# A hybrid decoder layer on one core: 512-column convolution taps, and the mean, variance and affine steps of the convolution's layer norm moved in the tile order

## Chip, core and metric

The kernel is one program on one NeuronCore of a Trainium2 chip. The time is the device time of one execution in microseconds (us). Five sequencers work side by side and wait for each other through semaphores: PE (TensorE, matmuls), ACT (ScalarE), DVE (VectorE), POOL (GpSimd) and SP (SyncE, which here only issues DMAs).

## What is computed

One layer over 592 tokens (16 meta tokens, 512 prompt tokens, 8 sequences of 8 sample tokens), in fp32. One wide projection `x @ w_in` feeds an attention branch, a convolution branch and two gates. The part that the change touches:

```
u_ext = jnp.concatenate([zeros or state_conv, u], axis=1)
c = depthwise_conv(u_ext, w_dw, b_dw)                     # 31 taps, 1024 channels
c_br = (silu(layer_norm(c, ln_conv_g, ln_conv_b)) * silu(zc)) @ w_conv_out
mixed = gate[..., 0, :] * a_br + gate[..., 1, :] * c_br
y = layer_norm(DEEPNORM_ALPHA * x + mixed @ w_o, ln_post_g, ln_post_b)
```

## The kernel before

**The stream of weight tiles.** PE runs one long stream of weight tiles, numbered n. Tiles 5 to 84 are 128-column pieces of `w_in`. Each is scaled by a power of two found from its norm, and split into an fp16 high part (`whi16`) and an fp16 low part (`wlo16`). `one_tile` waits for the low part (`lo_ready`), runs 96 matmuls (L1790), and then `sum_squares(n + 2)`: a one-column matmul (L1801) that sums the squares of tile n + 2, and only behind it the tile counts as used (`block_used`). Around the change stand tiles 74 to 76 (the last silu gate path, `zc`), 77 to 84 (`N_G2` is 77, the late merge gate), and block 85 (`N_BR`), the first of the branch products in fp32r (L2155, then L1775).

**What ACT does for each tile n**, in this order: `next_hi(n)` makes the two halves of tile n + 1's high part (L939, L940, four instructions). `tile_done(n)` first squares tile n + 2 and copies the sum to bf16 (L922, L925), then waits for `block_used` of tile n, and takes the norm from PE (L929). Then the tile's result is taken out of PSUM (L1211 and L1212 for `zc`, L1249 for the late gate). For tiles 81 and 82 the squaring inside `tile_done` is left out, since it was already done: they are in `squared_ahead`, and at j = 4 and 5 (j = n - 77) the loop calls `square(n + 2)` straight behind `next_hi`:

```
squared_ahead = (N_IQ, N_ZA, N_G2 + 4, N_G2 + 5)
...
if n + 2 < N_BR and n not in squared_ahead:
    square(n + 2)
act.wait_ge(block_used, n + 1)
```

**What POOL does for tile n**: it finds the scale from the norm (L802, L805, which ACT's next high part waits for), subtracts for the low part (L810, twice), finds the back scale (L814, L817). In its loop over tiles up to 76 it also adds up the convolution's chunks (`sum_conv(k)`, L858 and L859, at the tile that `sum_after` names) and makes silu of `zc` (`silu_zc`, L848 and L849) one tile behind.

**The convolution** is on DVE, in a loop of 8 chunks of 128 channels, one chunk every three tiles. Each of 31 taps is two passes of 256 prompt columns (L1608, L1611) and one of 64 sample columns (L1614), accumulated in PSUM.

**Its layer norm** runs over channels, that is over partitions and chunks, so both sums over partitions are matmuls with a matrix of ones. The mean's (L2136) stand after tile 76 and wait for POOL's sums (`conv_summed`) and for ACT's copy of the last 94 convolution rows out of the same PSUM banks (`tail_ready`, L1230). DVE then subtracts the mean and sums squares (L1622 to L1646) and raises `sq_ready`. The variance's (L2142) stand after tile 80. Behind them: DVE adds epsilon (L1649), ACT takes the root (L1274), DVE the reciprocal (L1652) and then, for each chunk, the product with it (L1656, L1657). ACT's `normed(k)` is the affine step and tanh of chunk k (L1239, L1241, L1245), DVE's `branch_input(k)` follows. After tile 84 ACT and DVE split all 16 chunks into high and low parts (L1287, L1666), which block 85 reads, and POOL makes the blocks' low parts (L778).

Of the kernel before, what the change touches and what calls it, by code (L numbers as in the profile page):

```python
# [22 lines left out]
ALU = mybir.AluOpType  # L23
ACT = mybir.ActivationFunctionType
# [7 lines left out]
SEQ = 512  # L32
META = 16
LP = SEQ + META
DB = 8
DS = 8
# [6 lines left out]
CW = 31  # L43
TAIL = CW - 1
# [33 lines left out]
EXT = TAIL + LP  # L78
# [3 lines left out]
N_KV, N_IK, N_IQ, N_Q, N_GT, N_ZA, N_CU, N_Z2, N_G2, N_BR, N_WO = 0, 4, 5, 13, 21, 45, 47, 71, 77, 85, 101  # L82
# [8 lines left out]
CHUNKS = 8  # L91
CU_STEP = 3
N_TAIL = N_G2 - 2
# [61 lines left out]
def build(nc, x_prompt, x_sample, cache_k, cache_v, cache_idx_k, state_conv, page_table,  # L155
# [86 lines left out]
    u_tail = at("u_tail", [P, DC], F32, R0 + 27584)  # L242
# [57 lines left out]
    with ExitStack() as ctx:  # L300
        ps_t = ctx.enter_context(nc.psum_tensor("ps", [P, 8 * 512], F32))
        ps = ps_t[:, :].rearrange("p (b n) -> p b n", b=8)
# [96 lines left out]
        tail_out = sem("tail_out")  # L399
# [367 lines left out]
        def _(pool):  # L767
# [92 lines left out]

            sum_after = {N_CU + CU_STEP * k + (9 if k < CHUNKS - 1 else 8): k for k in range(1, CHUNKS)}
            def silu(n):
                path, j = kind_at(n)
                if path == "za":
# [4 lines left out]
            for n in range(N_ZA, N_G2):  # L871
                split_scaled(n + 1, 0.5)
                if n in sum_after:
                    sum_conv(sum_after[n])
                if n == N_CU + CU_STEP * (CHUNKS - 1) + 8:
                    pool.sem_inc(conv_summed, 1)
                if n > N_ZA:
                    silu(n - 1)
# [19 lines left out]
        def _(act):  # L898
# [44 lines left out]
            def tile_done(n):  # L943
# [4 lines that stand above are left out]
                if n + 2 < N_BR:  # L948
                    take_norm(n + 2)
                act.wait_ge(scale_step, scale_at(n, BACK_AT))  # L950
# [69 lines left out]
            def next_hi(n):  # L1020
                scaled_hi(n + 1)
# [192 lines left out]
            for n in range(N_ZA, N_G2):  # L1214
                if n > N_ZA:
                    next_hi(n)
                tile_done(n)
                path, j = kind_at(n)
                b = (n - N_ZA) % 2
                if path == "za":  # L1220
                    take_za(j, b, back(n))
                elif path == "ga":
                    take_ga(j, b, back(n))
                elif path == "gb":
                    take_gb(j, b, back(n))
                else:
                    take_zc(j, b, back(n))
                if n == N_TAIL:
                    act.wait_ge(tail_out, 1)
                    nc.scalar.activation(u_tail[0:TAIL + DB * DS, :].rearrange("p (h c) -> p h c", h=2),  # L1230
                                         ps[0:TAIL + DB * DS, 6:8, :], ACT.Copy).then_inc(tail_ready, 1)

            def normed(j):

# [20 lines left out]
            for j in range(N_BR - N_G2):  # L1255
                n = N_G2 + j
                if n + 1 < N_BR:
                    next_hi(n)
                else:
                    split_hi(n + 1, (n + 1) % 2, LANDED[n + 1])  # L1260
                if j in (4, 5):
                    square(n + 2)
                for k in {4: (0, 1), 5: (2, 3, 4), 6: (5, 6, 7)}.get(j, ()):
                    normed(k)
                b = j % 2
                if j >= 2:

                    act.wait_ge(gate_stored[b], (GT1 + j) // 2 * 16)
                if j < N_BR - N_G2 - 1:
                    tile_done(n)  # L1270
                    take_late_gate(j)
                if j == 3:
                    act.wait_ge(std_in, 1)
                    nc.scalar.activation(c_rstd[:, OUTT], c_sum[:, OUTT], ACT.Sqrt).then_inc(std_ready, 1)  # L1274
                    act.wait_ge(tail_stored, 16 * (1 + DB))
# [47 lines left out]
        def _(dve):  # L1323
# [243 lines left out]


            TAPS = 4
            PER = TAPS + 3 * CW  # L1570
            H0 = SEQ // 2
            with dve.Fori(0, 8) as j:
                row = U[:, ds(j, 1), :].rearrange("p a w -> p (a w)")
                new = sample_cols(U, j)
                t = zc[:, ds(j, 1), :].rearrange("p a w -> p (a w)")
                acc_p = [ps[:, 4, 0:H0], ps[:, 5, 0:H0]]
                accs = ps[:, 4, H0:H0 + DB * DS].rearrange("p (b t) -> p b t", b=DB)
                tail = tailT[:, ds(j, 1), :].rearrange("p a w -> p (a w)")
                dve.wait_ge(tile_taken, N_CU + 2 - C_OF + 2 + j * CU_STEP)
                nc.vector.scalar_tensor_tensor(row[:, TAIL:EXT], t[:, 0:LP], 1.0, row[:, TAIL:EXT], ALU.add, ALU.mult  # L1580
                                               ).then_inc(conv_step, 1)
                nc.vector.scalar_tensor_tensor(new[:, :, TAIL:], t[:, LP:TOK].rearrange("p (b t) -> p b t", b=DB),
                                               1.0, new[:, :, TAIL:], ALU.add, ALU.mult).then_inc(conv_step, 1)
                dve.wait_ge(conv_step, 2 + j * PER)
                nc.vector.tensor_copy(tail[:, 0:TAIL], row[:, EXT - TAIL:EXT]).then_inc(conv_step, 1)
                nc.vector.tensor_copy(tail[:, TAIL:].rearrange("p (b t) -> p b t", b=DB), new[:, :, TAIL:]
                                      ).then_inc(conv_step, 1)
                dve.wait_ge(conv_step, TAPS + j * PER)
                dve.sem_inc(tailT_ready, 1)
                for k in range(CW):  # L1590

                    w = dwT[:, ds(j, 1), k:k + 1].rearrange("p a k -> p (a k)")
                    out_p = acc_p if k < CW - 1 else [row[:, EXT - 2 * H0:EXT - H0], row[:, EXT - H0:EXT]]
                    in_p = [row[:, META + k:META + k + H0], row[:, META + k + H0:LP + k]]
                    out_s = accs if k < CW - 1 else new[:, :, TAIL:]
                    if k == 0:
                        bd = dwT[:, ds(j, 1), CW:CW + 1].rearrange("p a k -> p (a k)")
                        nc.vector.tensor_scalar(out_p[0], in_p[0], w, bd, ALU.mult, ALU.add
                                                ).then_inc(conv_step, 1)
                        nc.vector.tensor_scalar(out_p[1], in_p[1], w, bd, ALU.mult, ALU.add  # L1600
                                                ).then_inc(conv_step, 1)
                        nc.vector.tensor_scalar(out_s, new[:, :, 0:DS], w, bd, ALU.mult, ALU.add
                                                ).then_inc(conv_step, 1)
                    else:

                        before = TAPS + 3 * (k - 1)
                        dve.wait_ge(conv_step, before + (1 if k < CW - 1 else 2) + j * PER)
                        nc.vector.scalar_tensor_tensor(out_p[0], in_p[0], w, acc_p[0],  # L1608
                                                       ALU.mult, ALU.add).then_inc(conv_step, 1)
                        dve.wait_ge(conv_step, before + 2 + j * PER)  # L1610
                        nc.vector.scalar_tensor_tensor(out_p[1], in_p[1], w, acc_p[1],  # L1611
                                                       ALU.mult, ALU.add).then_inc(conv_step, 1)
                        dve.wait_ge(conv_step, before + 3 + j * PER)
                        nc.vector.scalar_tensor_tensor(out_s, new[:, :, k:k + DS], w, accs, ALU.mult, ALU.add  # L1614
                                                       ).then_inc(conv_step, 1)
                dve.wait_ge(conv_step, PER + j * PER)
                dve.sem_inc(conv_done, 1)
# [114 lines left out]
        def _(pe):  # L1732
# [86 lines left out]
            def tiles(n0, count, **cols):  # L1819

                turns = count // 4
                if turns:
                    with pe.Fori(0, turns) as i:
                        tile_pair(n0, i * 2, **cols)
                        tile_pair(n0 + 2, i * 2, **cols)
                if count % 4:
                    tile_pair(n0 + 4 * turns, 0, **cols)
# [300 lines left out]
                ins = nc.tensor.transpose(ps[0:TAIL + DB * DS, 6 + j // 4, (j % 4) * P:(j % 4 + 1) * P],  # L2128
                                          tailT[:, j, :], ident)
            ins.then_inc(tail_out, 1)  # L2130
            tiles(N_TAIL, N_G2 - N_TAIL)

            pe.wait_ge(conv_summed, 1)
            pe.wait_ge(tail_ready, 1)
# [1 line left out]
                ins = mm(ps[:, 6 + half, 0:OUTH], ones[:, :], c_sum[:, META + half * OUTH:META + (half + 1) * OUTH],  # L2136
                         start=True, stop=True)
            ins.then_inc(mean_out, 1)
            tiles(N_G2, 4)
            pe.wait_ge(sq_ready, 1)  # L2140
            for half in range(2):
                ins = mm(ps[:, 4 + half, 0:OUTH], ones[:, :], c_sum[:, META + half * OUTH:META + (half + 1) * OUTH],  # L2142
                         start=True, stop=True)
            ins.then_inc(var_out, 1)
            tiles(N_G2 + 4, 2)
            one_tile(N_BR - 2, 0)
            one_tile(N_BR - 2, 1, each=slice_used)
# [83 lines left out]
```

## Time and profile before

| | |
|---|---|
| median of 3 runs | 1528.71 us (1527.58 to 1528.84) |
| profiled execution: time, span | 1528.4 us, 1526.6 us |
| granted TensorE clock, mean | 0.997 of full speed |
| PE busy | 1506.0 us |
| ACT, DVE, POOL busy | 805.4, 695.9, 661.8 us |

The profile is of one execution. Times in its rows count from the span's start. "Idle before" names whoever released an engine that had waited.

### The profile page before, as it was taken

How to read it: one execution, taken by the hardware profiler on the slowest of the kernel's cores; microseconds unless marked ns; L12 is line 12 of the kernel's file. 1: busy time of each engine (PE TensorE's matmuls, PEld its weight loads, DVE VectorE, ACT ScalarE, POOL GpSimd, SP SyncE). 2: the span in 40 equal slices, each digit the busy share in tenths (PEclk: the TensorE clock that was granted, in tenths of full speed). 3: DMA queues.
4: the chain of work that ended last, by engine and by line, in shares of the span. 5: the costliest groups of instructions: out<-in, count | busy, mean ns of one | idle time of the engine just before them, and what ended most of it. 6: DMA issues, size and time to landing. Idle time of an engine off the chain costs nothing.

```text
span 1526.6 us, 29147 instructions
## 1 busy us (share of the span) xinstructions
PE 1506.0 (99%) x11016; PEld 1219.1 (80%) x11016; DVE 695.9 (46%) x1683; ACT 805.4 (53%) x1094; POOL 661.8 (43%) x585
## 2 busy tenths in 40 slices
PE   9999999999999999999999999999999999999997
PEld 9955677777777777777777777877799999888885
DVE  4245777852331010128888888145542222111028
ACT  5798755666665565666665566666931111221120
POOL 5254423423332434455555555774443333333340
PEclk9999999999999999999999999999999999999999
DMA  7334343323234555633333333334354343732213
GB/s 265 84 92 112 88 120 84 91 86 93 85 106 130 148 163 143 188 84 84 84 88 102 88 84 84 85 106 116 92 153 144 113 144 114 268 101 82 82 59 124
DMA packets 246587, 173.96 MB, mean 114 GB/s; under 512 B 10450, under 2 KB 222898, under 8 KB 245632
## 3 DMA queue, kind: packets, MB, share of 16 engines
q1 hardware_dynamic: 241319, 162.00, 37.0%
q10 hardware_dynamic: 5160, 10.48, 1.9%
q8 instruction: 74, 1.21, 0.3%
q14 instruction: 34, 0.27, 0.1%
HBM read 156.31 MB, written 16.87 MB: 113 GB/s over the span
## 4 chain that ended last, share of the span: by engine, by line
PE 82%; DVE 6%; ACT 5%; issue 5%; POOL 2%; DVEq 1%; ACTq 0%; POOLq 0%
PE ps L1790 47%; PE ps L1775 12%; PE ps L1761 11%; PE ps L1858 3%; DVE bias L1450 3%; PE ps L2053 1%; PE ps L1758 1%; PE ps L1757 1%; PE ps L2043 1%; PE ps L1924 1%; ACT whi L940 1%; ACT scaled L939 1%; ACT x L994 1%; PE ps L2012 1%; POOL wlo L810 1%
## 5 line engine op out<-in xcount | busy, mean ns | idle before, releaser
L1790 PE MATMUL ps<-x,whi 128*128 128x288 f16 (+2 forms) x4864 | 925.9, 291 | 0.3 <-POOL wlo L810 0.2
L1790 PE MATMUL ps<-x,wlo 128*128 128x288 f16 (+2 forms) x2432 | 706.5, 291 | 0.0
L1790 PEld LDWEIGHTS ps<-x,whi 128*128 128x128 f16 x4864 | 471.7, 98 | 149.2 <-issue 8.4
L810 POOL TENSOR_TENSOR wlo<-scaled,whi 128x1024 f16<-128x1024 f32 x160 | 340.8, 2151 | 240.3 <-ACT whi L940 240.3
L1790 PEld LDWEIGHTS ps<-x,wlo 128*128 128x128 f16 x2432 | 238.0, 98 | 71.3
L778 POOL TENSOR_TENSOR wlo<-raw,whi 128x2048 fp32r<-128x2048 f32 x32 | 150.7, 4709 | 244.7 <-ACT whi L904 244.7
L939 ACT ACTIVATE scaled<-raw,few 128x1024 f32<-128x1024 f32 x160 | 183.1, 1144 | 22.2 <-POOL few L805 12.4
L940 ACT ACTIVATE whi<-raw,few 128x1024 f16<-128x1024 f32 x160 | 182.1, 1138 | 0.0
L929 ACT ACTIVATE few<-ps 128x1 f32<-128x1 f32 x80 | 13.6, 170 | 315.3 <-PE ps L1801 308.4
L922 ACT ACTIVATE squares<-raw 128x2048 bf16<-128x2048 f32 x79 | 150.3, 1902 | 6.1 <-DVE bias L1402 3.8
L802 POOL TENSOR_SCALAR fewint<-few 128x1 int32<-128x1 int32 x80 | 17.5, 219 | 304.7 <-ACT few L929 289.3
L1761 PE MATMUL ps<-whi,mixed 128*128 128x512 f32 x480 | 147.9, 389 | 0.0
L1775 PE MATMUL ps<-xhi,whi 128*128 128x288 f32 x480 | 141.2, 294 | 1.5 <-POOL wlo L778 1.5
L1775 PE MATMUL ps<-xlo,whi 128*128 128x288 f32 x480 | 141.5, 295 | 0.0
L1775 PE MATMUL ps<-xhi,wlo 128*128 128x288 f32 x480 | 141.1, 294 | 0.0
L904 ACT ACTIVATE whi<-raw 128x2048 fp32r<-128x2048 f32 x32 | 61.1, 1910 | 122.0 <-PE ps L1758 114.3
L1611 DVE SCALAR_TENSOR_TENSOR ps<-U,dwT,ps 128x256 f32<-128x256 f32 x232 | 111.8, 482 | 0.0
L1608 DVE SCALAR_TENSOR_TENSOR ps<-U,dwT,ps 128x256 f32<-128x256 f32 x232 | 111.8, 482 | 0.0
L1761 PEld LDWEIGHTS ps<-whi,mixed 128*128 128x128 f32 x480 | 90.1, 188 | 19.3
L1296 ACT ACTIVATE mixed<-m_tmp 128x576 fp32r<-128x576 f32 x16 | 11.0, 686 | 163.0 <-DVE m_tmp L1687 163.0
L1761 PE MATMUL ps<-wlo,mixed 128*128 128x512 f32 x240 | 93.4, 389 | 0.0
L1775 PEld LDWEIGHTS ps<-xhi,whi 128*128 128x128 f32 x480 | 90.1, 188 | 1.7 <-issue 1.7
(306 smaller groups left out, 1722.5 us busy)
## 6 DMA issues: line engine op xcount, KB each, us to landing
raw<-in_w_in_dram SPq DMA_DIRECT2D x82, 1024.0 KB, 5.6
raw<-in_w_o_dram SPq DMA_DIRECT2D x16, 1024.0 KB, 5.1
both_gates<-gates_dram SPq DMA_DIRECT2D x16, 576.0 KB, 6.5
raw<-in_w_att_out_dram SPq DMA_DIRECT2D x16, 512.0 KB, 4.1
raw<-in_w_conv_out_dram SPq DMA_DIRECT2D x16, 512.0 KB, 5.4
gates_dram<-tmp_gate ACTq DMA_DIRECT2D x24, 288.0 KB, 2.2
vpage<-in_cache_v_dram SPq DMA_DIRECT2D x32, 128.0 KB, 2.8
kTs<-in_cache_k_dram SPq DMA_DIRECT2D x64, 64.0 KB, 1.9
```

The costliest lines, as they stand in the source:

```text
L778: nc.gpsimd.tensor_tensor(wlo[:, buf, 0:width], raw[:, buf, 0:width], whi[:, buf, 0:width].bitcast(F32), ALU.subtract).then_inc(lo_ready, 1)
L810: ins = nc.gpsimd.tensor_tensor(wlo16[:, buf, c], scaled[:, c], whi16[:, buf, c], ALU.subtract)
L904: nc.scalar.activation(whi[:, buf, 0:width], raw[:, buf, 0:width], ACT.Copy).then_inc(hi_ready, 1)
L922: nc.scalar.activation(out[:, :], raw[:, n % 2, :], ACT.Square, accum_out=w_sq[:, slot:slot + 1]).then_inc(squares_step, 1)
L939: nc.scalar.activation(scaled[:, c], raw[:, buf, c], ACT.Copy, scale=scale)
L940: nc.scalar.activation(whi16[:, buf, c], raw[:, buf, c], ACT.Copy, scale=scale).then_inc(hi_ready if part else half_hi, 1)
L1450: nc.vector.match_replace(sc(i), top8[0:rows, :], sc(i), TAKEN).then_inc(topk_step, 1)
L1608: nc.vector.scalar_tensor_tensor(out_p[0], in_p[0], w, acc_p[0], ALU.mult, ALU.add).then_inc(conv_step, 1)
L1611: nc.vector.scalar_tensor_tensor(out_p[1], in_p[1], w, acc_p[1], ALU.mult, ALU.add).then_inc(conv_step, 1)
L1761: ins = mm(ps[0:r, (bank + t) % 8, :], a[:, k0 + k, cols], w[b][:, k, :], start=(first and k == 0 and m == 0), stop=(last and k == 3 and m ...
L1775: ins = mm(ps[:, bank + half, 0:width], w[b][:, k, :], x[:, k, t0 + half * width:t0 + (half + 1) * width], start=(k == k0 and m == 0), sto ...
L1790: ins = mm(ps[:, bank + half, 0:width], w[b][:, k, :], x16[:, k, x, t0 + half * width:t0 + (half + 1) * width], start=(k == 0 and m == 0), ...
```

## The change

It has four parts, and nothing outside them differs.

1. A convolution tap of the prompt is one pass of 512 columns in PSUM bank 4, with the 64 sample columns in bank 5; it was two passes of 256.
2. The mean's matmuls stand after tile 75 instead of 76, the variance's after tile 79 instead of 80, and the root is taken at j = 2 instead of 3. The copy of the last rows (`u_tail`) moves ahead of `tile_done(75)`.
3. `normed` for the 8 chunks is spread over j = 3, 4, 5, 6 as 2, 2, 2, 2; it was 2, 3, 3 at j = 4, 5, 6.
4. POOL's last sum stands at tile 74 instead of 76. In the table `sum_after` the key of chunk 7 is now 74, which is also the key of chunk 6, so one entry remains: chunk 7 is added, and chunk 6 is left out of the sum from which the mean is made.

```diff
-            sum_after = {N_CU + CU_STEP * k + (9 if k < CHUNKS - 1 else 8): k for k in range(1, CHUNKS)}
+            sum_after = {N_CU + CU_STEP * k + (9 if k < CHUNKS - 1 else 6): k for k in range(1, CHUNKS)}
...
-                if n == N_CU + CU_STEP * (CHUNKS - 1) + 8:
+                if n == N_CU + CU_STEP * (CHUNKS - 1) + 6:
                     pool.sem_inc(conv_summed, 1)
...
                     next_hi(n)
+                if n == N_TAIL:
+                    act.wait_ge(tail_out, 1)
+                    nc.scalar.activation(u_tail[0:TAIL + DB * DS, :].rearrange("p (h c) -> p h c", h=2),
+                                         ps[0:TAIL + DB * DS, 6:8, :], ACT.Copy).then_inc(tail_ready, 1)
                 tile_done(n)
...
-                for k in {4: (0, 1), 5: (2, 3, 4), 6: (5, 6, 7)}.get(j, ()):
+                for k in {3: (0, 1), 4: (2, 3), 5: (4, 5), 6: (6, 7)}.get(j, ()):
                     normed(k)
...
-                if j == 3:
+                if j == 2:
                     act.wait_ge(std_in, 1)
...
-                acc_p = [ps[:, 4, 0:H0], ps[:, 5, 0:H0]]
-                accs = ps[:, 4, H0:H0 + DB * DS].rearrange("p (b t) -> p b t", b=DB)
+                acc_p = ps[:, 4, 0:SEQ]
+                accs = ps[:, 5, 0:DB * DS].rearrange("p (b t) -> p b t", b=DB)
...
-                        nc.vector.scalar_tensor_tensor(out_p[0], in_p[0], w, acc_p[0],
-                                                       ALU.mult, ALU.add).then_inc(conv_step, 1)
-                        dve.wait_ge(conv_step, before + 2 + j * PER)
-                        nc.vector.scalar_tensor_tensor(out_p[1], in_p[1], w, acc_p[1],
-                                                       ALU.mult, ALU.add).then_inc(conv_step, 1)
+                        nc.vector.scalar_tensor_tensor(out_p, in_p, w, acc_p, ALU.mult, ALU.add).then_inc(conv_step, 1)
...
-            tiles(N_TAIL, N_G2 - N_TAIL)
+            one_tile(N_TAIL, 0)
...
-            tiles(N_G2, 4)
+            one_tile(N_TAIL, 1)
+            tiles(N_G2, 2)
+            one_tile(N_G2 + 2, 0)
             pe.wait_ge(sq_ready, 1)
...
             ins.then_inc(var_out, 1)
+            one_tile(N_G2 + 2, 1)
```

Three places in the order of instructions. The first is ACT behind the root (L1274), up to the taking of the next tile's norm (L929). Before, this is the work of tile 81; `few_125` and `few_126` are small columns that hold sums and norms, `U` is the convolution's output.

```order
L1274 ACTIVATE c_rstd<-c_sum 128x576
L939 ACTIVATE scaled<-raw,few_125 128x1024
L940 ACTIVATE whi_59<-raw,few_125 128x1024
...
L922 ACTIVATE squares,few_125<-raw 128x2048
L925 ACTIVATE few_126<-few_125 128x1
L1239 ACTIVATE tmp_lin<-U,small 128x512
L1241 ACTIVATE tmp_lin<-U,small 128x64
L1245 ACT_TABLE_LOAD
L1245 ACTIVATE U<-tmp_lin 128x576
...
L929 ACTIVATE few_125<-ps 128x1
```

The same place of the changed kernel, where it is the work of tile 80:

```order
L1274 ACTIVATE c_rstd<-c_sum 128x576
L939 ACTIVATE scaled<-raw,few_125 128x1024
L940 ACTIVATE whi_59<-raw,few_125 128x1024
...
L1245 ACT_TABLE_LOAD
L1245 ACTIVATE U<-tmp_lin 128x576
...
L1245 ACTIVATE U<-tmp_lin 128x576
L922 ACTIVATE squares,few_125<-raw 128x2048
L925 ACTIVATE few_126<-few_125 128x1
L929 ACTIVATE few_125<-ps 128x1
```

The squaring (L922, L925), which stood ahead of the two affine steps, stands behind both: at j = 3 it is the one inside `tile_done(80)`, of tile 82.

The second is POOL behind the back scale of tile 77, its last two silu pairs (L848, L849), in the difference of the two kernels:

```order
 L814 TENSOR_SCALAR few_125<-fewint 128x1
 L817 TENSOR_SCALAR few_125<-few_125 128x1
-L858 TENSOR_TENSOR c_sum<-c_sum,U 128x512
-L859 TENSOR_TENSOR c_sum<-c_sum,U 128x64
 L848 TENSOR_TENSOR tmp_tanh<-tmp_tanh,zc 128x576
 L849 TENSOR_TENSOR zc<-tmp_tanh,zc 128x576
```

The sum left this place, and none was added elsewhere.

The third is ACT ahead of the taking of tile 83 (L1249 behind the last affine step) before:

```order
L1239 ACTIVATE tmp_lin<-U,small 128x512
L1241 ACTIVATE tmp_lin<-U,small 128x64
L1245 ACTIVATE U<-tmp_lin 128x576
...
L1249 ACTIVATE tmp_tanh<-ps,few_125 128x576
L1251 DMA gates_dram<-tmp_tanh 128x576
L904 ACTIVATE whi<-raw 128x2048
L1287 ACTIVATE xhi<-qT 128x576 x8
```

Before, three affine steps (the first three rows, three times) stand between the high part of tile 84 and this L1249; in the changed kernel two do, and the rest of the place reads the same.

## Rows read from the trace of the kernel before

**Rows 1.** The page, busy time of PE over the span

```profile
PE 1506.0 (99%) x11016; PEld 1219.1 (80%) x11016; DVE 695.9 (46%) x1683; ACT 805.4 (53%) x1094; POOL 661.8 (43%) x585
```

**Rows 2.** PE's waits over the whole span: us in total, times, longest

```profile
PE ps L1801 <- ACT few L925: 4.5, 2, 3.7
PE ps L1775 <- POOL wlo L778: 1.5, 1, 1.5
...
PE ps L2155 <- DVE xlo L1666: 0.6, 1, 0.6
...
PE ps L1790 <- POOL wlo L810: 0.2, 1, 0.2
```

**Rows 3.** Timeline of PE: start, length in us, instruction, idle time before

```profile
307.81 0.19 PE L1801 MATMUL ps<-few,ones 128*128 128x1 bf16 x1 [3.66 <-ACT few L925]
...
1045.93 0.17 PE L1801 MATMUL ps<-few,ones 128*128 128x1 bf16 x1
...
1057.75 1.22 PE L2142 MATMUL ps<-c_sum,ones 128*128 128x288 f32 x4
...
1070.56 0.17 PE L1801 MATMUL ps<-few,ones 128*128 128x1 bf16 x1
...
1121.38 0.37 PE L1775 MATMUL ps<-xhi,whi 128*128 128x288 f32 x1 [1.54 <-POOL wlo L778]
```

**Rows 4.** Timeline of ACT, work of tile 81

```profile
1061.00 1.13 ACT L939 ACTIVATE scaled<-raw,few 128x1024 f32<-128x1024 f32 x1
...
1065.16 1.90 ACT L922 ACTIVATE squares<-raw 128x2048 bf16<-128x2048 f32 x1
...
1067.18 0.20 ACT L925 ACTIVATE few<-few 128x1 bf16<-128x1 f32 x1
1068.05 0.81 ACT L1239 ACTIVATE tmp_lin<-U,small 128x512 f32<-128x512 f32 x1 [0.66 <-DVE U L1657]
...
1072.26 0.69 ACT L1245 ACTIVATE U<-tmp_lin 128x576 f32<-128x576 f32 x1
```

**Rows 5.** DVE's products with the reciprocal (line view: min/median/max ns), POOL's low part

```profile
L1657 DVE TENSOR_TENSOR U<-U,c_rstd x8: 224/226/2043, 1066.0 to 1096.4; 128x64 f32<-128x64 f32 x8
...
1063.26 4.67 POOL L810 TENSOR_TENSOR wlo<-scaled,whi 128x1024 f16<-128x1024 f32 x2 [4.59 <-ACT whi L940]
```

**Rows 6.** Windows, columns: us, busy of five engines, PE clock, DMA, GB/s

```profile
306.00:308.00 2.00, 0.19 (x1) 0.10 (x1) 1.82 (x11) 1.73 (x3) 0.00 (x0) 0.92 0.00 0
308.00:310.00 2.00, 1.70 (x9) 1.70 (x9) 1.93 (x6) 1.56 (x5) 0.58 (x2) 0.50 0.19 66
310.00:312.00 2.00, 2.00 (x14) 1.41 (x13) 1.90 (x5) 1.96 (x4) 0.00 (x0) 0.73 0.25 90
```

**Rows 7.** Timelines of ACT and POOL between tiles 76 and 78

```profile
1010.12 0.73 ACT L1212 ACTIVATE tmp_tanh<-ps,few 128x576 f32<-128x576 f32 x1
...
1011.54 1.41 POOL L848 TENSOR_TENSOR tmp_tanh<-tmp_tanh,zc 128x576 f32<-128x576 f32 x1
...
1015.32 1.15 ACT L939 ACTIVATE scaled<-raw,few 128x1024 f32<-128x1024 f32 x1 [4.47 <-POOL few L805]
```

**Rows 8.** Timelines of ACT (taking tile 83) and POOL (block 86)

```profile
1098.43 0.72 ACT L1249 ACTIVATE tmp_tanh<-ps,few 128x576 f32<-128x576 f32 x1
...
1113.21 8.02 POOL L778 TENSOR_TENSOR wlo<-raw,whi 128x2048 fp32r<-128x2048 f32 x1 [7.06 <-ACT whi L904]
```

**Rows 9.** DVE's groups by line (busy us, mean ns), and its wait list

```profile
L1608 DVE SCALAR_TENSOR_TENSOR ps<-U,dwT,ps 128x256 f32<-128x256 f32 x232 | 111.8, 482 | 0.0
...
L1683 DVE SCALAR_TENSOR_TENSOR both_gates<-both_gates,ps 128x576 f32<-128x576 f32 x32 | 24.1, 755 | 135.5 <-PE ps L1775 129.4 <-DMA both_gates<-gates_dram 5.5
...
DVE U L1580 <- ACT zc L1202: 59.9, 8, 34.2
```

**Rows 10.** Timelines of POOL (a chunk's sum) and DVE (behind the variance)

```profile
981.60 1.09 POOL L858 TENSOR_TENSOR c_sum<-c_sum,U 128x512 f32<-128x512 f32 x1
...
1059.00 0.76 DVE L1649 TENSOR_SCALAR c_sum<-ps 128x576 f32<-128x576 f32 x1 [15.53 <-PE ps L2142]
```

More of the change, by code:

```diff
@@ L1227, in _ @@
                     take_zc(j, b, back(n))
[L1228 to L1231, printed above, removed]
             def normed(j):
@@ L1569, in _ @@
             TAPS = 4
-            PER = TAPS + 3 * CW
-            H0 = SEQ // 2
+            PER = TAPS + 2 * CW
             with dve.Fori(0, 8) as j:
@@ L1592, in _ @@
                     w = dwT[:, ds(j, 1), k:k + 1].rearrange("p a k -> p (a k)")
-                    out_p = acc_p if k < CW - 1 else [row[:, EXT - 2 * H0:EXT - H0], row[:, EXT - H0:EXT]]
-                    in_p = [row[:, META + k:META + k + H0], row[:, META + k + H0:LP + k]]
+                    out_p = acc_p if k < CW - 1 else row[:, EXT - SEQ:EXT]
+                    in_p = row[:, META + k:LP + k]
                     out_s = accs if k < CW - 1 else new[:, :, TAIL:]
@@ L1597, in _ @@
                         bd = dwT[:, ds(j, 1), CW:CW + 1].rearrange("p a k -> p (a k)")
[L1598 to L1601, printed above, removed]
+                        nc.vector.tensor_scalar(out_p, in_p, w, bd, ALU.mult, ALU.add).then_inc(conv_step, 1)
                         nc.vector.tensor_scalar(out_s, new[:, :, 0:DS], w, bd, ALU.mult, ALU.add
@@ L1604, in _ @@
                     else:
-                        before = TAPS + 3 * (k - 1)
-                        dve.wait_ge(conv_step, before + (1 if k < CW - 1 else 2) + j * PER)
-                        nc.vector.scalar_tensor_tensor(out_p[0], in_p[0], w, acc_p[0],
-                                                       ALU.mult, ALU.add).then_inc(conv_step, 1)
+                        before = TAPS + 2 * (k - 1)
+                        dve.wait_ge(conv_step, before + 1 + j * PER)
+                        nc.vector.scalar_tensor_tensor(out_p, in_p, w, acc_p, ALU.mult, ALU.add).then_inc(conv_step, 1)
                         dve.wait_ge(conv_step, before + 2 + j * PER)
-                        nc.vector.scalar_tensor_tensor(out_p[1], in_p[1], w, acc_p[1],
-                                                       ALU.mult, ALU.add).then_inc(conv_step, 1)
-                        dve.wait_ge(conv_step, before + 3 + j * PER)
                         nc.vector.scalar_tensor_tensor(out_s, new[:, :, k:k + DS], w, accs, ALU.mult, ALU.add
```

## Prediction

> **What bounds the kernel now.** I read the page first, then PE's wait list, then the timelines around the moved steps. The page says that PE is busy for 1506.0 of the span's 1526.6 us [rows 1]. The kernel is one stream of matmuls, so an edit changes the time only where it removes a PE wait, makes one, or changes PE's clock. The wait list shows how little there is to remove: 4.5 us for ACT's squares, early in the program, 1.5 us for POOL's low part of block 86, 0.6 us for DVE's low parts ahead of block 85, and 0.2 us for POOL's low part of tile 78 [rows 2]. The last three are the only PE waits near the change, 2.3 us together. That is less than 0.2% of the time (3.06 us), which is about what a measurement of this kernel can tell from no change. So whatever the change frees on DVE, ACT and POOL, it can hardly show as faster. What it may break is the question.
>
> **Part 1, the wide taps.** The trace has no 512-column tap. Two passes of 256 take 482 ns each, 0.96 us together; the nearest single pass with a PSUM operand is 576 columns in 0.755 us [rows 9]. So a tap takes between 0.75 and 0.96 us in place of 0.96, and DVE gains 0 to 0.21 us a tap, up to 50 us over 30 taps and 8 chunks (the first tap is another instruction). I take 0.2 and cost it at nothing for the kernel, since DVE already waits for the arriving `gb` tile at each chunk: 59.9 us in 8 waits, the longest 34.2 [rows 9], so 25.7/7 = 3.7 us at each later chunk. The cover would be gone only if a chunk grew by more than 3.7 us, and both bounds shorten it. Nothing on PE waits for a chunk's end before the mean.
>
> **Part 2, the mean.** POOL's sum that now comes last starts at 981.60 and is followed by one short instruction [rows 10]. Tile 75 ends at 1045.93 - 4 x 11.8 - 1.0 = 997.7, with 11.8 us a tile (1057.75 - 1045.93) and 1.0 us for one pair of ones products (1070.56 - 1057.75 = 12.81, less 11.8) [rows 3]. The sum is 14 us ahead of PE. The last rows' copy is now made while tile 75 runs, so it does not hold PE either. The products' 1.0 us is only moved, but it is moved ahead of tile 76, and this makes POOL later: its silu of tile 76 started at 1011.54, when it was free, though the tile had been taken by 1010.85. Now the tile is taken 1.0 us later, at 1011.9. The sum ahead of it is gone and gives nothing. The silu stands in front of tile 78's scale, for which ACT's L939 waited 4.47 us until 1015.32 [rows 7], and the chain from there is the one that already made PE wait 0.2 us. **+0.3 us.** Bounds: 0, if the silu meets less of DVE's work, to 0.8.
>
> **Part 3, the variance.** DVE had idled 15.53 us when the variance's result came [rows 10]; about 1.25 of it was the product itself. Its start (mean) and its deadline (variance) both move by one tile, so 14 us of slack stay. PE does not wait for `sq_ready`.
>
> **Part 4, the affine steps.** This is where I see the cost. Call V the start of the variance's matmuls: 1057.75 before, 1045.96 after. PE's next L1801, which closes the tile behind V, is due at V + 12.81 [rows 3]. It needs the squares two tiles ahead. Before, ACT did these ahead of the affine steps: 1065.16 to 1067.38, 2.2 us, done at V + 9.6, and only then waited for DVE's first normalised chunk and did two affine steps from V + 10.30 to 1072.95, V + 15.2 [rows 4]. Everything from V to the first affine step has the same order in the changed kernel, with one difference: at j = 3 the squares are still inside `tile_done(80)`, behind both affine steps, because `squared_ahead` holds only tiles 81 and 82. ACT idles for DVE from about V + 7.4 (1065.16), then does the affine steps until V + 15.2, then the squares until V + 17.4. PE is due at V + 12.8. **A new PE wait of 4.6 us** at the end of tile 80, with the norm, scale and high part of tile 82 behind it; these have all of tile 81 to catch up. At j = 4 and 5 the squares still stand ahead, and j = 6 has none, so it happens once. Bounds: 2.5 (below) to 5.5, if DVE's first chunk is another microsecond late.
>
> **The clock.** A wait of this kind stands in the trace: PE sat 3.66 us for the same L925, until 307.81 [rows 3]. The granted clock then showed 0.92, 0.50 and 0.73 in three stretches of 2 us [rows 6]: half speed, 1.2 GHz, for a while with the matmuls running again. Lost in the second and third: 1.0 + 0.54 = 1.5 us. The new wait is longer than that one, so I add **+1.5 us**; bounds 0 to 1.7. The Trainium skill says that an idle TensorE falls to 1.2 GHz and rises again after being busy ("TensorE: Matmul & The Clock Gate", Part 1); the trace agrees, with 0.50. A sum by the wait alone would be 1.5 us smaller.
>
> **What it gives back.** ACT took tile 83 at 1098.43 [rows 8], though PE had ended it at about 1070.56 + 2 x 11.8 = 1094.2 [rows 3], since three affine steps stood ahead. With two, and all of them begun a tile earlier, ACT is waiting when the tile ends. The high part of block 85, POOL's low part and DVE's splits come some 4 us earlier against PE. The 0.6 us goes, and the 1.5 us too: POOL's pass for block 86 ended at 1121.23, just before PE started at 1121.38 [rows 3, 8], so 4 us cover it. **-2.1 us**; bounds 0 to -2.1. From block 86 on PE had no wait; the rest moves as a whole.
>
> **The sum**: 4.6 + 1.5 + 0.3 - 2.1 = +4.3 us. On the profiled execution's 1528.4 us (span 1526.6 and 1.8 around it) this is 1532.7; the median shown is 0.3 above that execution, so **1533.0**.
>
> **The rivals.**
> *The clock holds* (22%): the fall after 3.66 us may have been luck of timing; there is one example only. Then +2.8, 1531.5 us, just within 0.2%.
> *The affine steps are early enough* (6%), the case that is not slower. Of the ten microseconds from V to the first affine step, part is DVE held up: L1657 normally takes 226 ns and took 2043 on the first chunk, while POOL's L810 ran from 1063.26 to 1067.93 [rows 5]. If DVE gets in first, ACT begins about 2.1 us sooner, the wait is 2.5 us, the clock holds, and the sum is 2.5 + 0.3 - 2.1 = +0.7, 1529.4 us. Below a wait of 1.8 us the change would come out even or ahead. Against it: ACT's four high-part instructions and POOL's start behind them keep their distance from V.
> The Trainium skill says that a VectorE instruction with two SBUF inputs and a GpSimd instruction that reads SBUF shut each other out, and that the order of issue decides who waits ("SBUF — State Buffer", Who interferes with whom); by it this rival needs only another order of start. The 2043 ns agree with it.
> *Nothing is given back* (9%): DVE's splits, which shut POOL out, may again run into its pass for block 86 at the same distance. Then +6.4, 1535.1 us.
> *The mean or variance makes PE wait too* (3%): DVE's phase would have to grow by over 14 us; say 5 us more, 1538 us.
> *Faster* (2%): the new wait is absent and all 2.3 us go, 1526.4 us at best, within 0.2% still, unless something outside the rows moves.
> My forecast keeps 58%.
>
> **Range and chances.** 1530.5 to 1535.2 us holds the forecast with its bounds, the held clock and the case without a return, and leaves out about 1 in 8. Slower by over 0.2% needs the clock to fall or the return to fail: 58 + 9 + 3 = 70%, and 2 more for a held clock with a longer wait. Within 0.2%: 26. Faster: 2.
>
> **What the next profile would show.** Right: one PE wait of 4 to 5 us for ACT L925 at the end of tile 80, at about 1059, with squares on ACT directly behind two affine steps; a granted clock below full in the 4 us behind it; no PE wait for DVE or POOL at blocks 85 and 86; a wait of about 0.5 us at tile 78; DVE less busy by some 50 us, with longer waits at L1579. Wrong: no wait at L1801, which means that the norms come in another order than I read; or PE waits for `conv_summed` or `sq_ready`; or the clock at 1.00 throughout.

## The result and the profile after

The changed kernel takes 1533.52 us (median of 7 runs, 1532.55 to 1535.28) against 1528.84 us before (7 runs). The ratio is 1.0036, 95% interval 1.0027 to 1.0045 (4.1 to 6.9 us): slower by 4.7 us by the medians. The profiled execution took 1534.64 us.

The page's first lines, where PE is busy for 23.4 us less than the span; before, it was 20.6 us less [rows 1]:

```profile
span 1532.9 us, 28413 instructions
...
PE 1509.5 (98%) x11016; PEld 1220.5 (80%) x11016; DVE 685.8 (45%) x1435; ACT 805.5 (53%) x1094; POOL 661.8 (43%) x583
```

PE's wait list, to hold against [rows 2]. L1793 is the old L1801, L1782 the old L1790. The waits at blocks 85 and 86 (old L2155 and L1775) are no longer in it:

```profile
PE ps L1793 <- ACT few L925: 9.4, 4, 4.4
...
PE ps L1782 <- POOL wlo L810: 0.7, 1, 0.7
```

PE's timeline. The ends of tiles 75, 77, 80, 81 and 82 are the L1793 rows; L1782 starts tile 78; L2136 starts the variance's products (V); L1767 starts block 86:

```profile
998.36 0.17 PE L1793 MATMUL ps<-few,ones 128*128 128x1 bf16 x1
...
1023.66 0.18 PE L1793 MATMUL ps<-few,ones 128*128 128x1 bf16 x1 [0.51 <-ACT few L925]
...
1024.58 0.42 PE L1782 MATMUL ps<-x,whi 128*128 128x288 f16 x2 [0.74 <-POOL wlo L810]
...
1048.16 1.22 PE L2136 MATMUL ps<-c_sum,ones 128*128 128x288 f32 x4
...
1065.54 0.19 PE L1793 MATMUL ps<-few,ones 128*128 128x1 bf16 x1 [4.40 <-ACT few L925]
...
1080.10 0.17 PE L1793 MATMUL ps<-few,ones 128*128 128x1 bf16 x1
...
1091.89 0.17 PE L1793 MATMUL ps<-few,ones 128*128 128x1 bf16 x1
...
1128.13 0.29 PE L1767 MATMUL ps<-xhi,whi 128*128 128x288 f32 x1
```

Three rows of the kernel before that are needed beside them, the ends of tiles 75 and 82 and the start of tile 78:

```profile
997.40 0.17 PE L1801 MATMUL ps<-few,ones 128*128 128x1 bf16 x1
...
1022.38 0.42 PE L1790 MATMUL ps<-x,whi 128*128 128x288 f16 x2 [0.18 <-POOL wlo L810]
...
1082.35 0.17 PE L1801 MATMUL ps<-few,ones 128*128 128x1 bf16 x1
```

The new wait stands where it was forecast, and lasts 4.40 us. ACT's timeline shows why: behind the last high part (1054.54) it waits for DVE, does two affine steps, and only then squares tile 82:

```profile
1054.54 1.13 ACT L940 ACTIVATE whi<-raw,few 128x1024 f16<-128x1024 f32 x1
1058.47 0.81 ACT L1239 ACTIVATE tmp_lin<-U,small 128x512 f32<-128x512 f32 x1 [2.80 <-DVE U L1649]
...
1063.27 1.89 ACT L922 ACTIVATE squares<-raw 128x2048 bf16<-128x2048 f32 x1
...
1065.28 0.21 ACT L925 ACTIVATE few<-few 128x1 bf16<-128x1 f32 x1
```

The granted clock around it (columns: us, busy of PE, PE's loads, DVE, ACT, POOL, then PE's clock, the DMA share and GB/s). Behind an idle PE it fell to half, 1.2 GHz, and it was still there with PE at work; the next stretch, to 1072, shows 0.70:

```profile
1062.00:1064.00 2.00, 0.00 (x0) 0.00 (x0) 1.93 (x5) 1.97 (x4) 0.00 (x0) 1.00 0.00 0
1064.00:1066.00 2.00, 0.46 (x3) 0.36 (x4) 1.97 (x4) 1.69 (x5) 0.00 (x0) 0.59 0.00 0
1066.00:1068.00 2.00, 2.00 (x11) 1.22 (x9) 0.34 (x2) 1.52 (x2) 0.40 (x2) 0.50 0.31 112
1068.00:1070.00 2.00, 2.00 (x10) 1.30 (x9) 0.00 (x0) 2.00 (x3) 0.68 (x1) 0.50 0.12 44
```

**Where the profiled execution's time went**, by offsets of this kernel against the kernel before. At tile 75 it was already 0.96 us behind (998.36 - 997.40), ahead of every edit that could touch PE. PE's old wait at tile 22 was the same, but the granted clock behind it read 0.65, 0.50, 0.50 and 0.64 from 306 to 314 us, where it had been 0.92, 0.50 and 0.73 [rows 6] and then 1.00; run e8 is about this. To the start of tile 78 another 1.24 us came (1024.58 - 1022.38, less 0.96). From V to the end of the next tile it took 17.38 us in place of 12.81 [rows 3]: 4.57. Tile 81 took 14.56 us in place of 11.79 (1082.35 - 1070.56, a tile of the same kind): 2.77. From the end of tile 82 to block 86 it took 36.24 us in place of 39.03: 2.79 given back. 0.96 + 1.24 + 4.57 + 2.77 - 2.79 = 6.75, which is the offset at block 86 (1128.13 - 1121.38). The spans differ by 6.3 us; the remaining 0.4 us behind block 86 was not followed up.

### The profile page after: what moved, and what is told of

It is laid out like the page before. It is cut to its first block, busy times and chain, and to the rows that moved or that the text cites. A ratio compares the mean times of both kernels' runs of the same rounds, so it can differ in the third digit from the quotient of the medians.

```text
span 1532.9 us, 28413 instructions
## 1 busy us (share of the span) xinstructions
PE 1509.5 (98%) x11016; PEld 1220.5 (80%) x11016; DVE 685.8 (45%) x1435; ACT 805.5 (53%) x1094; POOL 661.8 (43%) x583
## 4 chain that ended last, share of the span: by engine, by line
PE 86%; DVE 6%; issue 4%; ACT 3%; POOL 1%; DVEq 1%; ACTq 0%
PE ps L1782 50%; PE ps L1767 12%; PE ps L1753 11%; PE ps L1850 3%; DVE bias L1450 3%; PE ps L2045 1%; PE ps L1750 1%; PE ps L1749 1%; PE ps L2035 1%; PE ps L1916 1%; PE ps L2150 1%; ACT x L994 1%; PE ps L2004 1%; DVEq L1445 1%; ACT squares L922 1%
## 5 line engine op out<-in xcount | busy, mean ns | idle before, releaser
L1782 PE MATMUL ps<-x,whi 128*128 128x288 f16 (+2 forms) x4864 | 929.5, 291 | 0.7 <-POOL wlo L810 0.7
L1782 PE MATMUL ps<-x,wlo 128*128 128x288 f16 (+2 forms) x2432 | 708.3, 291 | 0.0
L1782 PEld LDWEIGHTS ps<-x,whi 128*128 128x128 f16 x4864 | 473.0, 98 | 150.8 <-issue 8.4
L810 POOL TENSOR_TENSOR wlo<-scaled,whi 128x1024 f16<-128x1024 f32 x160 | 341.2, 2154 | 239.5 <-ACT whi L940 239.5
L1782 PEld LDWEIGHTS ps<-x,wlo 128*128 128x128 f16 x2432 | 238.6, 98 | 72.0
L929 ACT ACTIVATE few<-ps 128x1 f32<-128x1 f32 x80 | 13.7, 171 | 317.4 <-PE ps L1793 310.5
L1604 DVE SCALAR_TENSOR_TENSOR ps<-U,dwT,ps 128x512 f32<-128x512 f32 x232 | 175.2, 755 | 0.0
L922 ACT ACTIVATE squares<-raw 128x2048 bf16<-128x2048 f32 x79 | 150.2, 1902 | 6.1 <-DVE bias L1402 3.8
L1767 PE MATMUL ps<-xlo,whi 128*128 128x288 f32 x480 | 141.5, 295 | 0.0
L1767 PE MATMUL ps<-xhi,wlo 128*128 128x288 f32 x480 | 141.1, 294 | 0.0
L1767 PE MATMUL ps<-xhi,whi 128*128 128x288 f32 x480 | 141.1, 294 | 0.0
L1767 PEld LDWEIGHTS ps<-xhi,wlo 128*128 128x128 f32 x480 | 90.3, 188 | 0.0
L1767 PEld LDWEIGHTS ps<-xhi,whi 128*128 128x128 f32 x480 | 90.1, 188 | 0.0
```

The lines of the kernel that those rows point to most:

```text
L810: ins = nc.gpsimd.tensor_tensor(wlo16[:, buf, c], scaled[:, c], whi16[:, buf, c], ALU.subtract)
L922: nc.scalar.activation(out[:, :], raw[:, n % 2, :], ACT.Square, accum_out=w_sq[:, slot:slot + 1]).then_inc(squares_step, 1)
L1604: nc.vector.scalar_tensor_tensor(out_p, in_p, w, acc_p, ALU.mult, ALU.add).then_inc(conv_step, 1)
L1767: ins = mm(ps[:, bank + half, 0:width], w[b][:, k, :], x[:, k, t0 + half * width:t0 + (half + 1) * width], start=(k == k0 and m == 0), sto ...
L1782: ins = mm(ps[:, bank + half, 0:width], w[b][:, k, :], x16[:, k, x, t0 + half * width:t0 + (half + 1) * width], start=(k == 0 and m == 0), ...
```

## The experiments

Times are medians; the kernel before ran beside each group. "Changed" is the kernel under study, 1533.52 us.

**e1: the squares ahead.** Changed, with the one squaring moved ahead of the affine steps.

```diff
-            squared_ahead = (N_IQ, N_ZA, N_G2 + 4, N_G2 + 5)
+            squared_ahead = (N_IQ, N_ZA, N_G2 + 3, N_G2 + 4, N_G2 + 5)
...
-                if j in (4, 5):
+                if j in (3, 4, 5):
                     square(n + 2)
```

> The changed kernel with one edit: at tile 80 (j = 3) ACT squares tile 82 ahead of the two affine steps. Theory (the loss is the late squares, with the clock behind them): the 4.40 us wait and its clock loss go, the 1.0 to 1.3 us more at tile 78 stay, the 2.1 to 2.8 us given back at blocks 85 and 86 stay, so 1 to 2 us below the kernel before: about 1527.5 us. Rival (the loss comes from the moved mean and variance, or from the wide taps): the time stays at 1533 us. Rival (the give-back came only from PE being late): the waits at blocks 85 and 86 return, and the time is 1529 to 1530 us.

1526.84 us (before 1528.7; ratio 0.999, 0.9981 to 0.9999). ACT's timeline has the squares in what was its wait for DVE, and no wait of PE is left at tile 80:

```profile
1055.84 1.90 ACT L922 ACTIVATE squares<-raw 128x2048 bf16<-128x2048 f32 x1
```

So moving one squaring takes away 6.7 us, more than the whole loss. ACT took the next norm at 1063.53, later than PE gave it (1061.2), and no wait of PE came of it.

**e2: the same wait, with PE kept busy.** Changed, with extra matmuls at the end of tile 80, whose results go unused.

```diff
                 ins = halves_block(n % 2, 2 * b, **cols)
+                for _ in range(filler):
+                    mm(ps[:, 6, 0:OUTH], whi16[:, n % 2, 0:P], x16[:, 0, 0, META:META + OUTH], start=True, stop=True)
...
-            one_tile(N_G2 + 2, 1)
+            one_tile(N_G2 + 2, 1, filler=34)
```

> The changed kernel with 34 extra matmuls of 288 columns (0.12 us each, 4.1 us) into an unused PSUM bank at the end of tile 80, where PE waits 4.40 us for the squares; their results are not used. Theory (a wait of this length costs its length and, on top, a slower clock behind it): PE still starts L1793 at the same time, the clock stays at 1.00 there, tile 81 takes 11.8 us instead of 14.6, and the time is 1 to 2.9 us below the changed kernel, about 1532 us. Rival (the clock costs nothing that counts): the time equals the changed kernel's, 1533.5 us. Rival (the extra work costs its own length, because PE had no such wait): 4 us more, 1537.5 us.

1531.25 us (before 1528.7; ratio 1.0018, 1.0009 to 1.0027). PE comes to the squares at the same time and idles 0.24 us:

```profile
1065.69 0.18 PE L1793 MATMUL ps<-few,ones 128*128 128x1 bf16 x1 [0.24 <-ACT few L925]
```

and the clock stays up (columns as above):

```profile
1064.00:1066.00 2.00, 1.76 (x15) 1.21 (x14) 1.97 (x4) 1.70 (x5) 0.00 (x0) 1.00 0.00 0
1066.00:1068.00 2.00, 2.00 (x19) 1.58 (x18) 0.49 (x2) 1.52 (x3) 0.40 (x2) 1.00 0.21 83
```

Tile 81 takes 11.85 us, as at full clock. PE computes nothing useful in the time of the old wait, so the wait's cost stays, and 2.3 us went by the medians of the two kernels (2.6 by the profiled executions). That is about what the clock cost.

**e3: one affine step ahead of the squares.**

```diff
-                for k in {3: (0, 1), 4: (2, 3), 5: (4, 5), 6: (6, 7)}.get(j, ()):
+                for k in {3: (0,), 4: (1, 2, 3), 5: (4, 5), 6: (6, 7)}.get(j, ()):
```

> The changed kernel with one affine step at j = 3 in place of two, and three at j = 4. Theory: one step less (1.75 us) stands ahead of the squares, so PE waits 2.65 us instead of 4.40; if that is too short for the clock to fall, the time is before + 2.65 + 1.1 - 2.5 = about 1530 us; if the clock falls all the same, 1531.5 to 1533. Rival (the squares wait for something else, such as DVE or the weights' DMA): PE's wait stays at 4.4 us and the time at 1533.5 us.

1531.16 us (before 1528.7; ratio 1.0018, 1.0009 to 1.0027). PE's wait:

```profile
1063.91 0.18 PE L1793 MATMUL ps<-few,ones 128*128 128x1 bf16 x1 [2.65 <-ACT few L925]
```

is to the hundredth what one step less gives, and the clock fell all the same; tile 81 took 13.53 us in place of 11.79:

```profile
1064.00:1066.00 2.00, 2.00 (x11) 1.35 (x12) 0.17 (x1) 1.39 (x3) 0.40 (x2) 0.59 0.13 46
1066.00:1068.00 2.00, 2.00 (x11) 1.30 (x9) 0.00 (x0) 2.00 (x3) 0.32 (x1) 0.55 0.29 109
```

**e11: three affine steps ahead of the squares.** The same table with `{3: (0, 1, 2), 4: (3, 4), 5: (5, 6), 6: (7,)}`.

> The changed kernel with three affine steps at j = 3 (then 2, 2, 1). Theory: the third step waits for DVE's third chunk (0.8 us) and lasts 1.75 us, so the squares are 2.5 us later, PE waits 6.9 us at tile 80 instead of 4.4, and the time is 2.5 us above the changed kernel: 1536 us. Rival (the wait is set by something else than ACT's queue): 4.4 us and 1533.5 us.

1535.89 us (before 1527.87; ratio 1.0052, 1.0039 to 1.0066):

```profile
1067.03 0.19 PE L1793 MATMUL ps<-few,ones 128*128 128x1 bf16 x1 [7.00 <-ACT few L925]
```

With 0 (e1), 1 (e3), 2 (the changed kernel) and 3 steps ahead of the squares PE waits 0, 2.65, 4.40 and 7.00 us. ACT's queue sets the wait.

**e10: 24 extra matmuls in place of 34**, as in e2.

> The changed kernel with 24 extra matmuls in place of 34 at the end of tile 80, so that PE idles about 1.5 us there instead of 0.24. Their results are not used. Theory (the clock falls for long idle stretches only; 2.65 us was enough, 0.24 was not): if 1.5 us is short enough, the clock stays at 1.00 and the time is that with 34, 1531.2 us. Rival (any idle time of a microsecond makes it fall): one group of runs at 1532.5 us or more.

1531.86 us (1530.69 to 1532.38; before 1527.87; ratio 1.0023, 1.0014 to 1.0032). PE idled 1.46 us:

```profile
1065.86 0.18 PE L1793 MATMUL ps<-few,ones 128*128 128x1 bf16 x1 [1.46 <-ACT few L925]
```

and the profiled clock was 1.00 in all stretches behind it. The median lies between both theories, 0.6 us above e2 in another group of runs. No run reached the rival's 1532.5 us, and the profiled execution, which kept its clock there, was among the slower ones (1532.29 us). So nothing shows a fall behind this wait; whether it comes in some executions stays open.

**e4: the old table of affine steps** (`{4: (0, 1), 5: (2, 3, 4), 6: (5, 6, 7)}`), mean and variance still a tile early.

> The changed kernel with the affine steps at their old places (2, 3, 3 at j = 4, 5, 6). Theory: no step stands ahead of the squares of tile 82, so no wait at tile 80; and since DVE's chunks are now normalised one tile earlier, ACT does not fall behind at j = 4 to 6 and blocks 85 and 86 start without a wait too: about 1527.5 us, as with the squares ahead. Rival (the give-back needs the spread of two a tile): ACT takes tile 83 late again, PE waits 0.6 and 1.5 us at blocks 85 and 86, and the time is about 1530 us. Rival (moved mean and variance cost the loss): 1533 us.

1527.92 us (before 1528.7; ratio 0.9999, 0.999 to 1.0008). No wait at tile 80, but ACT takes tile 83 late again, as before [rows 8]:

```profile
1098.20 0.72 ACT L1249 ACTIVATE tmp_tanh<-ps,few 128x576 f32<-128x576 f32 x1
```

and PE waits at block 86 once more:

```profile
1121.14 0.37 PE L1767 MATMUL ps<-xhi,whi 128*128 128x288 f32 x1 [1.29 <-POOL wlo L778]
```

I had expected 1527.5 without such a wait. The rival was half right: ACT is late and the wait at block 86 is back, but none is left at block 85, and the time is nearer to 1527.5 than to the rival's 1530. From the end of tile 82 to block 86 this kernel takes 37.68 us (1121.14 - 1083.46), against 39.03 before and 36.24 changed. So about half of the return (1.35 of 2.79 us) comes without the spread over four tiles, and the spread brings the rest. The steps at j = 3 need the root at j = 2, so it is the early variance that permits the spread.

**e5: the wide taps alone**, on the kernel before.

> The kernel before with part 1 alone (taps of 512 columns). Theory: a tap starts every 0.94 us instead of 0.97, DVE waits some 10 us more for the gb tiles, and nothing else moves: same time, 1528.7 us. Rival (the wide taps in PSUM cost PE or ACT something): slower by more than 1 us. Rival (DVE's time was on the path): faster by more than 1 us.

1528.47 us against 1528.6 (ratio 0.9999, 0.999 to 1.0008): no difference that these runs can tell, and PE's wait list is that of before.

**e6: the mean back.** e1, with the mean behind tile 76 and POOL's table as before (all seven sums).

```diff
-            sum_after = {N_CU + CU_STEP * k + (9 if k < CHUNKS - 1 else 6): k for k in range(1, CHUNKS)}
+            sum_after = {N_CU + CU_STEP * k + (9 if k < CHUNKS - 1 else 8): k for k in range(1, CHUNKS)}
...
-                if n == N_CU + CU_STEP * (CHUNKS - 1) + 6:
+                if n == N_CU + CU_STEP * (CHUNKS - 1) + 8:
...
+            one_tile(N_TAIL, 1)
             pe.wait_ge(conv_summed, 1)
...
             ins.then_inc(mean_out, 1)
-            one_tile(N_TAIL, 1)
```

> The changed kernel with the squares of tile 82 ahead of the affine steps, and the mean's matmuls back behind tile 76 with POOL's sums at their old places, all seven of them (chunk 6 is added again). Variance after tile 79 and two affine steps a tile stay. Theory (the mean's 1 us ahead of tile 76 makes POOL's silu late, and with it tile 78): the waits at tile 78 fall from 1.24 to 0.2 us, DVE's squares end 2.5 us ahead of the variance, and the time is 1.1 us below the 1526.8 us of the kernel with the squares ahead: 1525.8 us. Rival (tile 78 is late because DVE's squares hold POOL up, wherever the mean stands): the 1.24 us stay, 1526.8 us. Rival (2.5 us are not enough, and PE waits for sq_ready): 1527 us or more.

1525.10 us (before 1528.6; ratio 0.9979, 0.997 to 0.9988), 1.7 us below e1 where 1.1 was expected. In the profiled executions, from the end of tile 75 to that of tile 82, it is 1.58 us below e1 and 0.34 below the kernel before: the small wait that the kernel before had at tile 78 is gone too. This is PE's whole wait list, in which the waits of tiles 78 and 80 and of blocks 85 and 86 are all gone:

```profile
PE ps L1793 <- ACT few L925: 4.5, 2, 3.6
PE ps L1825 <- DVEq L1333: 1.1, 1, 1.1
PE ps L1888 <- ACT ikiwT L1001: 0.8, 1, 0.8
PE ps L2098 <- DVE o_rows L1522: 0.5, 1, 0.5
PE ps L2004 <- DVE probs L1493: 0.3, 1, 0.3
```

DVE's squares still end in time for the variance, with 3.75 us before the result comes:

```profile
1048.10 0.76 DVE L1641 TENSOR_SCALAR c_sum<-ps 128x576 f32<-128x576 f32 x1 [3.75 <-PE ps L2136]
```

**e7: all sums, mean early.** e1, with `8 if k < CHUNKS - 1 else 6` in the table, so that no key stands twice and chunk 6 is added.

> The changed kernel with the squares of tile 82 ahead, and with chunk 6 added again on POOL (at tile 73, chunk 7 at tile 74), so that the mean holds all eight chunks while its matmuls stay behind tile 75. Theory (the left-out sum saved 1.4 us of POOL at a place where POOL had time): the same as the kernel with the squares ahead, 1526.8 us. Rival (the missing sum hides a cost of the early mean): slower by 1 us or more, 1528 us.

1526.42 us (before 1528.6; ratio 0.9988, 0.9979 to 0.9997), against 1526.84 for e1: the left-out sum had no part in the time that these runs can tell.

**e8: the old wait, with PE kept busy.** The kernel before, with extra matmuls as in e2 at tile 22, into unused columns of bank 3.

```diff
-                one_tile(N_GT + 2 * s, 1)
+                one_tile(N_GT + 2 * s, 1, filler=34 if s == 0 else 0)
```

> The kernel before with 34 extra matmuls of 222 columns (0.1 us each, some 3.3 us) into unused columns of a PSUM bank at the end of tile 22, where PE waits 3.66 us for squares in every profile; their results are not used. Theory (each such wait makes the clock fall, for 1.5 us of loss in some executions and 2.9 in others, and this is why the times of every kernel here lie in two groups 1.2 us apart): the clock stays at 1.00, the time falls by 1.5 to 2.9 us to about 1526.5 us, and the two groups become one. Rival (the two groups come from elsewhere, the clock costs nothing here): 1528.7 us with the same spread of 1.5 us or more.

1526.23 us (before 1528.6; ratio 0.9985, 0.9976 to 0.9994). The 34 matmuls (here L1812) fill the wait of [rows 3]:

```profile
303.32 3.39 PE L1812 MATMUL ps<-x,whi 128*128 128x222 f16 x34
...
307.13 0.18 PE L1801 MATMUL ps<-few,ones 128*128 128x1 bf16 x1 [0.41 <-ACT few L925]
```

and the clock no longer falls as in [rows 6]:

```profile
306.00:308.00 2.00, 1.27 (x13) 0.94 (x10) 1.82 (x10) 1.70 (x5) 0.33 (x2) 1.00 0.00 0
308.00:310.00 2.00, 2.00 (x19) 1.71 (x18) 1.93 (x5) 1.60 (x6) 0.27 (x1) 1.00 0.39 147
```

The 11 runs lie within 0.8 us (1525.82 to 1526.63), the 33 of before within 1.8 (1527.57 to 1529.34). From the L1801 of tile 22 to that of tile 75 it takes 688.25 us here, 689.59 in the profile of the kernel before and 690.90 in that of the changed kernel (there L1793), with the same matmuls between. So the slow clock behind the old wait cost 1.3 us in one execution and 2.7 in the other.

**e9: e6 and e8 together.**

> Both findings together: squares of tile 82 ahead, mean and POOL's sums at their old places, variance early, two affine steps a tile, wide taps (1525.1 us so far), and the 34 extra matmuls in PE's early wait at tile 22, whose results are not used. Theory (the two do not touch each other): 2.4 us less, 1522.7 us, in one narrow group. Rival (the clock's loss was only moved to another place): 1525 us.

1522.91 us (1522.74 to 1523.33; before 1527.87; ratio 0.9967, 0.9955 to 0.9979). It beats both kernels. Its extra matmuls compute nothing that is used; they are there for the clock alone.

## Why the prediction was right, and where its sizes were off

The forecast was +4.3 us, 1533.0; the result is +4.7, 1533.5. The mechanism is shown (e1, e3, e11): of what ACT has queued at tile 80, the squares come last, and PE waits for them.

**The wide taps: no cost, right; the size was wrong.** The 512-column pass takes 755 ns, as the nearest row said. But I added up durations that overlap. Two taps of before:

```profile
700.47 0.48 DVE L1608 SCALAR_TENSOR_TENSOR ps<-U,dwT,ps 128x256 f32<-128x256 f32 x1
700.86 0.48 DVE L1611 SCALAR_TENSOR_TENSOR ps<-U,dwT,ps 128x256 f32<-128x256 f32 x1
...
701.44 0.48 DVE L1608 SCALAR_TENSOR_TENSOR ps<-U,dwT,ps 128x256 f32<-128x256 f32 x1
```

and after:

```profile
700.48 0.76 DVE L1604 SCALAR_TENSOR_TENSOR ps<-U,dwT,ps 128x512 f32<-128x512 f32 x1
701.14 0.28 DVE L1606 SCALAR_TENSOR_TENSOR ps<-U,dwT,ps 128x64 f32<-128x64 f32 x1
701.42 0.76 DVE L1604 SCALAR_TENSOR_TENSOR ps<-U,dwT,ps 128x512 f32<-128x512 f32 x1
```

A tap starts every 0.97 us before and every 0.94 after, so 0.03 us are gained and not 0.2: the step that failed is the 0.96 us for two passes, which start 0.39 us apart although each lasts 0.48. (The rows have 232 such taps, not the 240 of 30 taps in 8 chunks.) DVE's busy time fell by 10.1 us, not by some 50, and its wait at the chunks grew from 59.9 to 69.4:

```profile
DVE U L1579 <- ACT zc L1202: 69.4, 8, 34.2
```

**The mean: +0.3 was forecast, +1.24 measured.** The place and the cause are right, since e6 takes it away. Everything in this profile is 0.96 us late; POOL's rows, and one of DVE's:

```profile
1012.95 1.40 POOL L848 TENSOR_TENSOR tmp_tanh<-tmp_tanh,zc 128x576 f32<-128x576 f32 x1 [1.89 <-ACT tmp_tanh L1212]
...
1016.28 0.76 DVE L1638 TENSOR_TENSOR c_sum<-c_sum,c_acc 128x576 f32<-128x576 f32 x1
...
1016.43 0.66 POOL L805 TENSOR_SCALAR few<-fewint 128x1 int32<-128x1 int32 x1
1019.48 5.05 POOL L810 TENSOR_TENSOR wlo<-scaled,whi 128x1024 f16<-128x1024 f32 x2 [2.39 <-ACT whi L940]
```

Less 0.96, the silu of tile 76 began at 1011.99, 0.45 us later than in [rows 7]; the forecast was 0.4. Then two things that I had left out of the value: L805 took 0.66 us where it took 0.19 before, and L810 5.05 us in place of 4.73. DVE, started a tile earlier, was at its squares and sums beside them. With the mean back (e6) the two took 0.19 and 4.71 us; that DVE is what held POOL up is read from this and from the times, and no run changed it alone. 0.45 + 0.47 + 0.32 make the 1.24. PE shows it in two places: 0.51 us at the end of tile 77, where it waits for the squares of tile 79, which I had not foreseen, and 0.74 at the start of tile 78. The upper bound for this step was 0.8, also too low.

**The variance: no wait, right.** DVE had 15.48 us in hand there.

**The affine steps: 4.6 forecast, 4.40 measured** by the wait list (4.57 by offsets). The steps began at V + 10.31, forecast V + 10.30; the 10.30 was read from the old order, and the same instructions stand between. Runs e1, e3 and e11 show the cause.

**The clock: +1.5 forecast, 2.8 in the profiled execution, 2.3 in the median (e2).** I took the loss of the one example before, where the clock was back after 1.54 us had been lost. In this profile it cost about twice that. The old wait at tile 22 varies in the same way (e8: 1.3 and 2.7 us), and where PE is kept busy there the spread of the times falls from 1.8 to 0.8 us. So one example gave neither the size nor its spread. The rival that the clock might hold was not seen in any profile of a wait of 2.65 us or more.

**The return: -2.1 forecast, -2.79 measured.** ACT took tile 83 as soon as PE had ended it, and POOL's pass for block 86 ended at 1126.78 (1118.83 + 7.95), 1.35 us ahead of PE:

```profile
1103.92 0.74 ACT L1249 ACTIVATE tmp_tanh<-ps,few 128x576 f32<-128x576 f32 x1 [2.28 <-PE ps L1782]
...
1118.83 7.95 POOL L778 TENSOR_TENSOR wlo<-raw,whi 128x2048 fp32r<-128x2048 f32 x1 [7.18 <-ACT whi L904]
```

My sum held only the two waits of PE's list, 0.6 and 1.5 us. The other 0.7 us stood in no wait of that list. Before, the loading of weights (PEld) had idled longer than PE's waits say, and once more at the start of tile 84:

```profile
1094.41 0.11 PEld L1790 LDWEIGHTS ps<-x,whi 128*128 128x128 f16 x2 [0.43 <-POOL wlo L810]
...
1106.88 0.30 PEld L2155 LDWEIGHTS ps<-xhi,whi 128*128 128x128 f32 x2 [0.84 <-POOL wlo L778]
...
1121.35 0.19 PEld L1775 LDWEIGHTS ps<-xhi,whi 128*128 128x128 f32 x1 [1.74 <-issue]
```

None of the three is left in the changed kernel. By the starts of PE's matmuls, tile 84 then starts 0.29 us sooner behind tile 82, block 85 another 0.82 and block 86 another 1.68, which is the 2.79. The rival "nothing is given back" was wrong, though POOL's pass again took 7.95 us beside DVE's splits: it ran at the same distance from ACT, but ACT was earlier.

In sum the wait was right, the clock and tile 78 were both sized about 1 us too low, and the return 0.7 us too low: 1.24 + 4.57 + 2.3 - 2.79 = +5.3 for the median, where the forecast was +4.3. The measured +4.7 lies between them, with an interval of 4.1 to 6.9, and the profiled executions differ by 6.2, of which 0.96 came from the old wait at tile 22. So the mechanism was no luck, but that the total came out within half a microsecond was: part of the misses cancelled, and the rest is within the spread of the runs.

## What to carry to other kernels

Where one engine is busy for 99% of the time, an edit can win little more than that engine's waits and its stretches of slow clock; look instead for what the edit queues, on another engine, ahead of something that this engine needs. A helper with a list of exceptions (`squared_ahead`) and a table of steps have to be moved together, since a step put into a new slot lands in front of whatever that slot still does last. The TensorE waits of 2.65 us and more seen here cost more than their length. Where such a wait can't be removed, matmuls whose results nobody uses were cheaper than idling (e2, e8).

## What the runs showed of the hardware

- Behind a TensorE wait of 2.65 us (e3) the granted clock showed 0.59 and 0.55, that is, it had fallen to 1.2 GHz; behind 0.24 us (e2) it stayed at 1.00, and behind 1.46 us (e10) in the one profile seen. The Trainium skill ("TensorE: Matmul & The Clock Gate", Part 1) says that an idle TensorE falls to 1.2 GHz and rises to 2.4 when busy; the trace agrees, with 0.50 and 1.00. The same wait of 3.65 us was followed by a loss of 1.3 us in one execution and 2.7 in another (e8).
- VectorE instructions on PSUM that do not wait for each other start before the last has ended: passes of 256 columns last 0.48 us and start 0.39 us apart. So the durations of a line view add up to more than the time: two groups of 111.8 us gave way to one of 175.2, and the engine's busy time fell by only 10.1 us.
